# A two-layer diffusion trunk with 64 experts: gates by ScalarE's own sigmoid functions, a second set of PSUM banks in the mixing stage, and the experts' hidden rows turned on VectorE

## The chip, the cores and the metric

The kernel runs on one core of a Trainium2 chip. Its engines are named as the profile names them: PE (TensorE, matmuls; PEld is its weight load), DVE (VectorE), ACT (ScalarE), POOL (GpSimd) and SP (SyncE, which issues most transfers). The metric is the device time of one execution in microseconds; less is better.

## The reference, cut to what matters

Two layers work on 1024 tokens of 1024 numbers. Each has a token mixer (attention in layer 0, a Fourier transform in layer 1), a normalisation, and a mixture of experts:

```python
def post_norm(x, y, g, b):
    z = DEEPNORM_ALPHA * x + y
    return _normalize(z, LN_EPS) * g + b

def moe_ffn(tok, router_w, router_bias, w_gate, w_up, w_down, s_gate, s_up, s_down):
    scores = jax.nn.sigmoid(tok @ router_w)            # 64 experts
    sel = scores + router_bias
    ...                                                # the best 4 of 8 groups, in them the best 8 experts
    wts = wts / jnp.sum(wts, axis=-1, keepdims=True) * ROUTED_SCALE
    ...                                                # the rows of an expert together, in blocks
    def body(y, b):
        xb = x_pad[rows]
        hb = jax.nn.silu(xb @ w_gate[e]) * (xb @ w_up[e])      # hidden width EXPERT_FF = 256
        return y.at[rows].add((hb @ w_down[e]) * wb[:, None]), None
    ...
    shared = (jax.nn.silu(tok @ s_gate) * (tok @ s_up)) @ s_down
    return y[:T] + shared
```

`silu(a)` is `a * sigmoid(a)`. All numbers are fp32.

## The kernel before, in words

Every stage is a block of five programs, one for each engine, that meet at semaphores; each engine does its own row of work in the order in which the code issues it. Nothing is moved by a scheduler. Two stages of each layer are touched.

`mix` takes the tokens in eight tiles of 128. For tile `t`, PE's `mixed(t)` makes the mixer's output (eight matmuls for each half of the 1024 columns, L1308) in the two PSUM banks `psY`; DVE's `norms(t)` reads them (L320 is its first instruction), normalises the tile twice, and writes the tile `u`; `turn_blocks` turns it by 32x32 blocks and ACT's `move_u` (L1239) puts the blocks in their places, so that PE can multiply from it. `gate_up` and `down` are the shared expert, `score` the router's logits. DVE's `hidden(t)` makes the hidden rows of the shared expert from ACT's `exp(-a)`: add one, reciprocal, times `a`, times the up half. PE's `turn_h` turns them. Behind the last tile DVE computes the routing, in between the last four calls of `hidden`; the router's scores go through the same exponential, add and reciprocal.

`experts` takes the routed rows in 71 blocks of 128 rows for each layer (the tables UNITS and ORDER fix how many units of 32 rows an expert has and which follows which) and then one or more blocks for what did not fit. A block belongs to one expert or is cut between two, and then in pieces of 64 or 32 rows, which PE runs side by side. Per block `b`: POOL gathers the rows (L1529); DVE turns 32x32 blocks of them (L1600), ACT copies the blocks to their places (L1749, sixteen copies); PE multiplies with the gate and up weights (L1828); ACT makes `exp(-a)` (L1761); DVE's `hidden` makes the hidden rows (L1605 to L1609); PE's `turn_hidden` turns them with two transposes into the PSUM bank `psH` (L1850); ACT copies them to `hT` (L1766); PE multiplies with the down weights (L1862); DVE's `weigh` scales the result (L1638), and POOL adds it to memory by an indirect transfer (L1541), one at a time. Further instructions find the indices of the block four further on (L1564 on DVE, L1796 on PE, L1579 to L1587 on DVE).

The order on PE is written so that the turn of block `b-1` stands inside the gate/up matmuls of block `b`:

```python
gate_up(b, par, range(SPLIT))        # SPLIT = 5 of 8
turn_hidden(b - 1, 1 - par)
gate_up(b, par, range(SPLIT, KT))
...
down(b - 1)
```

On DVE a block is: one-hot rows of block `b+4`, `turn_blocks(b+2)`, `hidden(b)`, `indices(b+4)`, `targets(b-1)`, `weigh(b-1)`. SP loads three weight tensors of 1 MB for each expert into a ring of four places, `ring` (two of them lie in the older tensors `wide_t` and `wide_w`, and the trace calls them so); a place is loaded again when the expert four before has been used.

Of the kernel before, what the change touches and what calls it, by code (L numbers as in the profile page):

```python
# [17 lines left out]
ALU = mybir.AluOpType  # L18
# [4 lines left out]
P = 128  # L23
# [179 lines left out]
def trunk(nc, A, out):  # L203
# [9 lines left out]
    with ExitStack() as whole:  # L213
# [762 lines left out]
        def mix(layer, src, w, logits, place, moving, ids, skey, slots, small,  # L976
# [3 lines left out]
            with ExitStack() as ctx:  # L980
# [8 lines left out]
                e = sb("sh_e", [P, FF])  # L989
                hid = sb("sh_h", [P, FF])  # L990
# [41 lines left out]
                psD = ps("mixD", [P, 2, 512])  # L1032
                psP, psC = psY[:, 0], psY[:, 1, 0:2 * E].rearrange("p (a e) -> p a e", a=2)
# [15 lines left out]
                with nc.Block(no_gpsimd_drain=True) as block:  # L1049
# [42 lines left out]
                    def _(dve):  # L1092
                        tt, ts = dve.tensor_tensor, dve.tensor_scalar

                        def norms(t):
# [4 lines left out]
                            link(post_norm(dve, link, r, psY[:].rearrange("p a b -> p (a b)"), z, xs, xs, gate1, lnp, 2 * t + 1))  # L1100
# [12 lines left out]
                        def hidden(t):  # L1113
                            link = Links(dve, hown, t * 3)
# [24 lines left out]
                        link(ts(sc, sc, 1.0, None, ALU.add))  # L1139
                        link(dve.reciprocal(sc, sc))  # L1140
# [91 lines left out]
                    def _(act):  # L1232
                        def move_u(t):
# [50 lines left out]
                        act.activation(sc, logits[:], ACT.Exp, scale=-1.0).then_inc(sc_done, 1)  # L1284
# [17 lines left out]
                    def _(pe):  # L1302
                        def mixed(t):
                            if t >= 1:
                                pe.wait_ge(own, 9 * (t - 1) + 1)
                            for c in range(2):
                                for k in range(KT):
                                    last = pe.matmul(psY[:, c], src[:, k, t * P:(t + 1) * P], w[:, k, c * 512:(c + 1) * 512],  # L1308
                                                     start=k == 0, stop=k == KT - 1)
# [99 lines left out]
        def experts(layer, place, moving, ids, skey, ring, slots, small, w_in, wd_in, load_in, load_down, expert, spent,  # L1409
# [7 lines left out]
            with ExitStack() as ctx:  # L1417
# [7 lines left out]
                e = sb("ex_e", [P, FF])  # L1425
                hid = sb("ex_h", [P, 2, FF])
                hT = sb("ex_hT", [P, FF])
# [11 lines left out]
                psI, psH = ps("exI", [P, 512]), ps("exH", [P, 512])  # L1439
# [4 lines left out]
                H_mm, hT_done, d_mm, y_done, out_idx = (sem(n) for n in ("H_mm", "ex_hT_done", "ex_d_mm", "ex_y_done", "out_idx"))  # L1444
                h_own, all_added = sem("ex_h_own"), sem("all_added")
# [4 lines left out]
                HAND, AHEAD, SPLIT, Q = 2, 4, 5, P // UNIT  # L1450
# [26 lines left out]
                with nc.Block(no_gpsimd_drain=True) as block:  # L1477
# [81 lines left out]
                    def _(dve):  # L1559
# [42 lines left out]
                        def hidden(b, par, lag):  # L1602
                            link = Links(dve, h_own, b * 3)
# [8 lines left out]

                        def hidden_over(b, i):
                            link = Links(dve, h_own, b * 3)
                            dve.wait_ge(e_done, b + 1)
                            link(dve.tensor_scalar(e[:], e[:], 1.0, None, ALU.add))
                            link(dve.reciprocal(e[:], e[:]))
                            link(dve.tensor_tensor(e[:], psG[GP][:, 0], e[:], ALU.mult))
                            dve.wait_ge(g_mm, b + 1)
                            dve.wait_ge(H_mm, b)  # L1620
# [89 lines left out]
                        hidden(0, 0, 2)  # L1710
                        for b in range(1, T):
# [10 lines left out]
                            hidden(b, par, 2)  # L1722
# [8 lines left out]
                        with dve.Fori(0, blocks(dve)) as i:  # L1731
                            onehot_over(T + 1 + i, i + 1, 1)
                            hidden_over(T + i, i)
                            indices(T + 1 + i, GP, 1)
# [6 lines left out]
                    def _(act):  # L1741
                        def move(b, par):
# [29 lines left out]
                        for b in range(1, T):  # L1772
                            turned(b - 1)
# [5 lines left out]
                        turned(T - 1)  # L1779
                        act.wait_ge(table_in, 16)  # L1780
                        with act.Fori(0, blocks(act)) as i:
                            act.wait_ge(gate_mm, i + 1)
                            act.wait_ge(h_done, T + i)
                            act.activation(e[:], psG[GP][:, 0], ACT.Exp, scale=-1.0).then_inc(e_done, 1)
                            turned(T + i)
# [3 lines left out]
                    def _(pe):  # L1789
# [29 lines left out]
                        def gate_up(b, par, some):  # L1819
                            if some[0] == 0:  # L1820
                                for s, _, _, _, _ in turns[b]:
                                    if first[s] == b:
                                        pe.wait_ge(w_in[s % RING], 32 * (s // RING + 1))
                                columns_ready(pe, b)
                                after(pe, h_done, b, 2)
# [604 lines left out]
```

## Time and profile before

| | |
|---|---|
| time, median of 3 runs | 2809.39 us (2807.58 to 2810.41) |
| profiled execution | 2809.19 us, span 2807.3 us, granted clock of TensorE 0.983 |
| PE busy | 2681.7 us, 96% of the span, 13994 matmuls |
| DVE busy | 1872.4 us, 67% |
| ACT busy | 1415.9 us, 50% |
| POOL busy | 504.2 us, 18% |
| moved by DMA | 705.64 MB, mean 251 GB/s |

Two stretches of some 800 us each, 750 to 1570 us and 1930 to 2760 us of the span, are the stage `experts` of the two layers; the stages `mix` stand before them, from about 520 and 1700 us. Busy times of an engine say how much it has to do, not whether another waits for it; that is in the waits and in the order of time.

### The profile page before, as it was taken

What the parts mean: (1) busy time and instruction counts of PE and PEld (TensorE: products, weight loads), DVE (VectorE), ACT (ScalarE), POOL (GpSimd) and SP (SyncE); (2) the same over time, 40 slices, a digit from 0 to 9 for tenths busy, and PEclk for the clock granted to TensorE, in tenths of its full rate; (3) what the DMA queues carried; (4) which work ended last, traced back from release to release, by engine and by line L of the source; (5) the groups of instructions that cost most, each with busy time, mean ns of one, the idle gap of its engine ahead of it and who ended that gap; (6) DMA issues with size and microseconds to landing.
All of it is one profiled execution on the core that took longest, in us unless ns stands there. A gap on an engine that the chain in (4) does not pass through costs nothing. (4 is left out here: it accounts for less than half of the span.)

```text
span 2807.3 us, 40611 instructions
## 1 busy us (share of the span) xinstructions
PE 2681.7 (96%) x13994; PEld 1210.3 (43%) x13995; DVE 1872.4 (67%) x3463; ACT 1415.9 (50%) x3310; POOL 504.2 (18%) x404
## 2 busy tenths in 40 slices
PE   7999999999899999999999798997999999999996
PEld 2444666445333443434434374443433334333332
DVE  4996666576667666667666645766676667666656
ACT  1113666343166666666666242322666666666651
POOL 0000000110022222222222211100222222222222
PEclk9999999999999999999999999998999999999998
DMA  9777400201499999999999722016999999998996
GB/s 367 259 267 206 156 16 9 81 30 48 193 352 340 334 309 344 353 351 337 369 333 344 224 98 88 30 53 266 324 301 354 305 376 347 341 376 290 323 349 209
DMA packets 147094, 705.64 MB, mean 251 GB/s; under 512 B 18987, under 2 KB 24363, under 8 KB 94665
## 3 DMA queue, kind: packets, MB, share of 16 engines
q1 hardware_dynamic: 104252, 556.14, 50.7%
q0 software_dynamic: 42336, 144.81, 20.8%
q8 instruction: 113, 1.85, 0.3%
q10 hardware_dynamic: 304, 2.11, 0.2%
q14 instruction: 89, 0.73, 0.1%
HBM read 597.50 MB, written 114.84 MB: 254 GB/s over the span
## 5 line engine op out<-in xcount | busy, mean ns | idle before, releaser
L1749 ACT ACTIVATE xT<-xt_blocks 32x256 f32<-32x256 f32 x2208 | 913.8, 414 | 43.1 <-DVE xt_blocks L1600 15.5
L1828 PE MATMUL exG<-ring,xT 128*32 128x512 f32 (+2 forms) x2352 | 699.7, 597 | 3.1 <-DMA ring<-in_exp_w_up_dram 3.0
L1828 PEld LDWEIGHTS exG<-ring,xT 128*32 128x32 f32 (+2 forms) x2352 | 231.5, 140 | 308.5 <-issue 304.6
L1862 PE MATMUL exD<-ring,ex_hT 128*32 128x512 f32 (+2 forms) x1176 | 355.6, 605 | 2.4 <-DVE wide_w L1638 2.4
L1828 PE MATMUL exG<-wide_w,xT 128*32 128x512 f32 (+2 forms) x1072 | 330.5, 599 | 1.5 <-DMA ring<-in_exp_w_up_dram 1.5
L1605 DVE TENSOR_SCALAR ex_e<-ex_e 128x256 f32<-128x256 f32 x142 | 42.2, 297 | 426.5 <-ACT ex_e L1761 415.2
L1541 POOL DMA_INDIRECT y_scratch<-wide_w,idx_out x142 | 232.2, 1635 | 523.2 <-DMA y_scratch<-wide_w,idx_out 446.0
L1828 PE MATMUL exG<-wide_t,xT 128*32 128x512 f32 (+2 forms) x1024 | 322.4, 599 | 1.8 <-DVE xT L1594 1.8
L1529 POOL DMA_INDIRECT wide_t<-u_scratch,idx x144 | 150.1, 1042 | 742.7 <-DVEq L1589 611.8
L1606 DVE RECIPROCAL ex_e<-ex_e 128x256 f32<-128x256 f32 x142 | 248.9, 1753 | 4.8
L1308 PE MATMUL mixY<-wide_w,wide_t 128*128 128x512 f32 x512 | 226.1, 600 | 13.1 <-DVE mod L320 6.8
L1761 ACT ACTIVATE ex_e<-exG 128x256 f32<-128x256 f32 x142 | 54.5, 384 | 314.7 <-PE exG L1828 312.4
L1638 DVE SCALAR_TENSOR_TENSOR wide_w<-exD,w_all,mod 128x1024 f32<-128x1024 f32 x142 | 182.3, 1284 | 10.6 <-PE exD L1862 9.6
L1600 DVE STREAM_TRANSPOSE xt_blocks<-wide_t 128x1024 f32<-128x1024 f32 x138 | 171.8, 1245 | 26.1 <-ACT xT L1749 16.4
L1564 DVE TENSOR_TENSOR mod<-place,slots 128x1024 bf16<-128x1024 f32 (+3 forms) x196 | 174.1, 912 | 4.5 <-PEq L234 3.6
L1862 PEld LDWEIGHTS exD<-ring,ex_hT 128*32 128x32 f32 (+2 forms) x1176 | 116.1, 141 | 128.9 <-issue 128.0
L1862 PE MATMUL exD<-wide_w,ex_hT 128*32 128x512 f32 (+2 forms) x536 | 164.2, 597 | 0.0
L1828 PEld LDWEIGHTS exG<-wide_w,xT 128*32 128x32 f32 (+2 forms) x1072 | 103.5, 136 | 140.2 <-issue 140.2
L793 DVE TENSOR_REDUCE mx<-pair 128x1 f32<-128x640 f32 (+1 forms) x128 | 100.6, 787 | 94.4 <-PE pair L921 94.4
L1862 PE MATMUL exD<-wide_t,ex_hT 128*32 128x512 f32 (+2 forms) x512 | 162.1, 601 | 0.0
L1766 ACT ACTIVATE ex_hT<-exH 128x256 f32<-128x256 f32 x144 | 55.3, 384 | 210.6 <-PE exH L1850 210.6
L1239 ACT ACTIVATE u2T<-mod 32x256 f32<-32x256 f32 x224 | 92.7, 414 | 125.6 <-DVE mod L1111 123.0
(367 smaller groups left out, 3483.7 us busy)
## 6 DMA issues: line engine op xcount, KB each, us to landing
ring<-in_exp_w_gate_dram SPq DMA_DIRECT2D x64, 1024.0 KB
ring<-in_exp_w_up_dram SPq DMA_DIRECT2D x64, 1024.0 KB
ring<-in_exp_w_down_dram SPq DMA_DIRECT2D x64, 1024.0 KB
wide_t<-in_exp_w_gate_dram SPq DMA_DIRECT2D x34, 1024.0 KB
wide_t<-in_exp_w_up_dram SPq DMA_DIRECT2D x34, 1024.0 KB
wide_t<-in_exp_w_down_dram SPq DMA_DIRECT2D x34, 1024.0 KB
wide_w<-in_exp_w_gate_dram SPq DMA_DIRECT2D x32, 1024.0 KB
wide_w<-in_exp_w_up_dram SPq DMA_DIRECT2D x32, 1024.0 KB
```

Of the source, the lines that this page charges most:

```text
L793: dve.tensor_reduce(mx[:, p % 2, j:j + 1], halves_of(p, pair[p % 2])[j], AX, ALU.max).then_inc(own, 1)
L1239: last = act.activation(uT[m * UNIT:(m + 1) * UNIT, t % DEEP, :, a * UNIT:(a + 1) * UNIT], parts[a * UNIT:(a + 1) * UNIT, m], ACT.Copy)
L1308: last = pe.matmul(psY[:, c], src[:, k, t * P:(t + 1) * P], w[:, k, c * 512:(c + 1) * 512], start=k == 0, stop=k == KT - 1)
L1529: pool.indirect_dma_start(out=xg[:, par], out_offset=None, in_=u_dram, in_offset=bass.IndirectOffsetOnAxis(ap=idx[:, par:par + 1], axis=0) ...
L1541: pool.indirect_dma_start(out=y_dram[layer], out_offset=bass.IndirectOffsetOnAxis(ap=idx_out[:, par:par + 1], axis=0), in_=yo[:, par], in_ ...
L1564: last = dve.tensor_tensor(hot[:, par, :, at:at + n], place[:, :, r:r + 1].to_broadcast([P, NT, n]), slots[:, start:start + n].unsqueeze(1 ...
L1600: dve.transpose(xt[:], xg[:, par]).then_inc(blocks_done, 1)
L1606: link(dve.reciprocal(e[:], e[:]))
L1638: dve.scalar_tensor_tensor(out=yo[:, par], in0=psD[:].rearrange("p a b -> p (a b)"), scalar=w_all[:, ds(b, 1)], in1=gate2, op0=ALU.mult, o ...
L1749: last = act.activation(xT[m * UNIT:(m + 1) * UNIT, par, :, a * UNIT:(a + 1) * UNIT], parts[a * UNIT:(a + 1) * UNIT, m], ACT.Copy)
L1828: last = pe.matmul(psG[par][p:p + m], xT[:, par, k, p:p + m], ring[s % RING][:, 0:2, k * FF:(k + 1) * FF], start=k == 0, stop=k == KT - 1)
L1862: last = pe.matmul(psD[p:p + m, c], hT[:, k * P + p:k * P + p + m], ring[s % RING][:, 2, k * D + c * 512:k * D + (c + 1) * 512], start=k = ...
```

## The change

Four things are changed.

The gates. In `mix` ACT makes the sigmoid itself (`ACT.Sigmoid`), for the shared expert and for the router's scores; DVE's add and reciprocal go, the product with `a` stays. In `experts` ACT makes `silu(a)` (`ACT.Silu`), and of DVE's four instructions only the last product stays. At the start of each of the two stages ACT uses the function once on one column.

The banks. `mixed(t)` writes `psY` for even tiles and the two banks of `psT` for odd ones, and waits for DVE's reading of tile `t-2` instead of `t-1`.

The turn. DVE's new `spread` turns the hidden rows with sixteen transposes, each of a 32x32 block of both halves of the 256 columns, straight to their places in `hT`, which now has two places. PE's `turn_hidden`, the bank `psH`, ACT's copy and the semaphores between them go, and the gate/up matmuls of a block stand together.

The waits. `hidden` of a block waits for the turn of the block two before, `spread` for the `down` that last read its place.

```diff
+mixed_in = [psY[:], psT[:].rearrange("p (a k) c -> p a (k c)", a=2)]
 # mix, DVE
-link(ts(e[:], e[:], 1.0, None, ALU.add))
-link(dve.reciprocal(e[:], e[:]))
 link(tt(e[:], psG[:, 0], e[:], ALU.mult))
...
-link(ts(sc, sc, 1.0, None, ALU.add))
-link(dve.reciprocal(sc, sc))
 # mix, ACT
+act.activation(first_use[:], ones[:, 0:1], ACT.Sigmoid)
...
-act.activation(e[:], psG[:, 0], ACT.Exp, scale=-1.0).then_inc(e_done, 1)
+act.activation(e[:], psG[:, 0], ACT.Sigmoid).then_inc(e_done, 1)
 # mix, PE
-if t >= 1:
-    pe.wait_ge(own, 9 * (t - 1) + 1)
+if t >= 2:
+    pe.wait_ge(own, 9 * (t - 2) + 1)
 # experts, DVE
+def hidden(b, par):
     dve.wait_ge(e_done, b + 1)
-    link(dve.tensor_scalar(e[:], e[:], 1.0, None, ALU.add))
-    link(dve.reciprocal(e[:], e[:]))
-    link(dve.tensor_tensor(e[:], psG[par][:, 0], e[:], ALU.mult))
-    after(dve, H_mm, b, lag)
+    at_least(dve, hT_done, b - 1)
     dve.tensor_tensor(hid[:, par]..., e[:]..., psG[par][:, 1]..., ALU.mult).then_inc(h_done, 1)
+def spread(b, par, free):
+    dve.wait_ge(h_done, b + 1)
+    at_least(dve, d_mm, free)
+    for a in range(Q):
+        for m in range(Q):
+            last = dve.transpose(
+                hT[m * UNIT:(m + 1) * UNIT, par].rearrange("p (k t) -> p k t", k=FK)[:, :, a * UNIT:(a + 1) * UNIT],
+                hid[a * UNIT:(a + 1) * UNIT, par].rearrange("t (k p) -> t k p", k=FK)[:, :, m * UNIT:(m + 1) * UNIT])
+    last.then_inc(hT_done, 1)
...
-hidden(b, par, 2)
+hidden(b, par)
+spread(b, par, b)
 # experts, ACT
-act.activation(e[:], psG[par][:, 0], ACT.Exp, scale=-1.0).then_inc(e_done, 1)
-def turned(b):
-    act.wait_ge(H_mm, b + 1)
-    act.wait_ge(d_mm, b + 1)
-    act.activation(hT[:], psH[:, 0:FF], ACT.Copy).then_inc(hT_done, 1)
+act.activation(e[:], psG[par][:, 0], ACT.Silu).then_inc(e_done, 1)
 # experts, PE
-gate_up(b, par, range(SPLIT))
-turn_hidden(b - 1, 1 - par)
-gate_up(b, par, range(SPLIT, KT))
+gate_up(b, par)
```

On PE, in the loop of `experts`, three blocks stood so before (`exG` are the gate/up matmuls, `exH` the turn, `exI` the indices, `exD` the down matmuls):

```order
L1828 MATMUL exG_9<-ring,xT 128x512 x5
L1850 MATMUL exH<-ident,ex_h 128x128 x2
L1828 MATMUL exG_9<-ring,xT 128x512 x3
L1796 MATMUL exI<-moving,mod 128x6 x8
L1862 MATMUL exD<-ring,ex_hT 32x512 x16
L1828 MATMUL exG_9<-ring,xT 128x512 x5
L1850 MATMUL exH<-ident,ex_h 128x128 x2
L1828 MATMUL exG_9<-ring,xT 128x512 x3
L1796 MATMUL exI<-moving,mod 32x6 x32
L1862 MATMUL exD<-ring,ex_hT 128x512 x4
```

and stand so in the changed kernel:

```order
L1828 MATMUL exG_9<-ring,xT 128x512 x8
L1797 MATMUL exI<-moving,mod 128x6 x8
L1854 MATMUL exD<-ring,ex_hT 32x512 x16
L1828 MATMUL exG_9<-ring,xT 128x512 x8
L1797 MATMUL exI<-moving,mod 32x6 x32
L1854 MATMUL exD<-ring,ex_hT 128x512 x4
```

The turn is gone and the eight matmuls of a block are one run; the indices and the down matmuls keep their places.

On DVE a block of the same loop was, from the turn of the gathered rows to the scaling of the block before (`ex_e` the gate, `ex_h` the hidden rows, `wide_w` the scaled output):

```order
L1600 STREAM_TRANSPOSE xt_blocks<-wide_t 128x1024
L1605 TENSOR_SCALAR ex_e<-ex_e 128x256
L1606 RECIPROCAL ex_e<-ex_e 128x256
L1607 TENSOR_TENSOR ex_e<-exG_9,ex_e 128x256
L1609 TENSOR_TENSOR ex_h<-ex_e,exG_9 128x128x2
L1579 COPY pick<-exI 128x6
```

and is now

```order
L1601 STREAM_TRANSPOSE xt_blocks<-wide_t 128x1024
L1606 TENSOR_TENSOR ex_h<-ex_e,exG_9 128x128x2
L1616 STREAM_TRANSPOSE ex_hT<-ex_h 32x2x32 x16
L1580 COPY pick<-exI 128x6
L1581 TENSOR_REDUCE w_all<-pick 128x1
```

Three instructions of 256 columns went, and sixteen of 32 partitions and 64 columns came, behind the product and ahead of the indices.

On PE in `mix`, the first tiles of a layer (the piece of the difference, with - before and + now):

```order
-L1308 MATMUL mixY<-wide_w,wide_t 128x512 x48
+L1308 MATMUL mixY<-wide_w,wide_t 128x512 x16
+L1308 MATMUL mixT<-wide_w,wide_t 128x512 x16
+L1308 MATMUL mixY<-wide_w,wide_t 128x512 x16
 L1336 MATMUL mixR<-w_router,u2T 128x64 x8
-L1308 MATMUL mixY<-wide_w,wide_t 128x512 x16
+L1308 MATMUL mixT<-wide_w,wide_t 128x512 x16
 L1336 MATMUL mixR<-w_router,u2T 128x64 x8
```

The order is the same; every second tile goes to the other pair of banks.

## Rows read from the trace of the kernel before

**Rows 1.** Stages: busy us of each engine, count, granted clock, DMA share, GB/s

```profile
770.00:1540.00 770.00, 766.37 (x4406) 299.73 (x4405) 526.14 (x1003) 508.46 (x1239) 179.59 (x136) 1.00 0.98 344
1960.00:2730.00 770.00, 763.54 (x4412) 298.51 (x4412) 523.53 (x1000) 502.55 (x1225) 181.59 (x135) 1.00 0.97 337
1330.00:1400.00 70.00, 70.00 (x438) 28.41 (x431) 49.11 (x98) 47.89 (x117) 16.65 (x13) 1.00 1.03 373
```

**Rows 2.** Waits: engine and line, released by; us in total, times, longest

```profile
PE exG L1828 <- DMA ring<-in_exp_w_up_dram: 4.6, 2, 3.0
```

**Rows 3.** PE in order of time, one block: start us, us, line, tiles, count

```profile
1209.32 4.45 PE L1828 MATMUL exG<-wide_t,xT 128*128 128x512 f32 x10
1213.61 0.38 PE L1850 MATMUL exH<-ident,ex_h 128*128 128x128 f32 x2
1213.83 2.74 PE L1828 MATMUL exG<-wide_t,xT 128*128 128x512 f32 x6
...
1216.68 3.65 PE L1862 MATMUL exD<-ring,ex_hT 128*64 128x512 f32 x16
1220.26 4.56 PE L1828 MATMUL exG<-wide_t,xT 128*128 128x512 f32 x10
```

**Rows 4.** DVE in order of time, same block; in brackets the wait before

```profile
1206.12 0.29 DVE L1605 TENSOR_SCALAR ex_e<-ex_e 128x256 f32<-128x256 f32 x1 [3.21 <-ACT ex_e L1761]
...
1208.23 0.42 DVE L1607 TENSOR_TENSOR ex_e<-exG,ex_e 128x256 f32<-128x256 f32 x1
1208.69 0.61 DVE L1609 TENSOR_TENSOR ex_h<-ex_e,exG 128x256 f32<-128x256 f32 x1
...
1210.41 1.28 DVE L1638 SCALAR_TENSOR_TENSOR wide_w<-exD,w_all,mod 128x1024 f32<-128x1024 f32 x1
...
1217.02 0.29 DVE L1605 TENSOR_SCALAR ex_e<-ex_e 128x256 f32<-128x256 f32 x1 [2.77 <-ACT ex_e L1761]
```

**Rows 5.** PE in order of time, first tiles of the mixing stage, layer 0

```profile
520.84 13.97 PE L1308 MATMUL mixY<-wide_w,wide_t 128*128 128x512 f32 x32 [1.74 <-PEq L234]
536.20 14.00 PE L1308 MATMUL mixY<-wide_w,wide_t 128*128 128x512 f32 x32 [1.39 <-DVE mod L320]
551.69 13.97 PE L1308 MATMUL mixY<-wide_w,wide_t 128*128 128x512 f32 x32 [1.49 <-DVE mod L320]
...
567.89 14.00 PE L1308 MATMUL mixY<-wide_w,wide_t 128*128 128x512 f32 x32 [0.50 <-DVE mod L320]
```

**Rows 6.** PE in order of time, routing part, waits for hidden rows

```profile
700.21 0.44 PE L1322 MATMUL mixR<-ident,sh_h 128*128 128x128 f32 x2 [0.71 <-DVE sh_h L1120]
...
711.28 0.44 PE L1322 MATMUL mixR<-ident,sh_h 128*128 128x128 f32 x2 [0.32 <-DVE sh_h L1120]
...
723.81 0.44 PE L1322 MATMUL mixR<-ident,sh_h 128*128 128x128 f32 x2 [1.33 <-DVE sh_h L1120]
```

**Rows 7.** PE in order of time, a block cut in pieces of 32

```profile
817.82 0.61 PE L1828 MATMUL exG<-wide_t,xT 128*32 128x512 f32 x3
...
818.73 0.63 PE L1828 MATMUL exG<-wide_t,xT 128*32 128x512 f32 x3
```

**Rows 8.** ACT in order of time, start of the program

```profile
0.72 1.28 ACT L580 ACT_TABLE_LOAD   x1 [0.72 <-PEq L2420]
```

**Rows 9.** Groups of instructions: line, form, count; busy us, mean ns; idle before

```profile
L1749 ACT ACTIVATE xT<-xt_blocks 32x256 f32<-32x256 f32 x2208 | 913.8, 414 | 43.1 <-DVE xt_blocks L1600 15.5
...
L1600 DVE STREAM_TRANSPOSE xt_blocks<-wide_t 128x1024 f32<-128x1024 f32 x138 | 171.8, 1245 | 26.1 <-ACT xT L1749 16.4 <-DMA wide_t<-u_scratch,idx 4.2 <-issue 0.5
```

**Rows 10.** DVE in order of time, routing part

```profile
712.26 1.11 DVE L1166 MAX8 wide_w<-wide_w 128x8 f32<-128x64 f32 x8
```

**Rows 11.** DVE in order of time, second tile of the mixing stage

```profile
550.32 1.23 DVE L320 TENSOR_TENSOR mod<-mixY,mod 128x1024 f32<-128x1024 f32 x1 [0.96 <-PE mixY L1308]
```

**Rows 12.** POOL in order of time, issues of accumulating transfers, layer 1

```profile
2257.57 1.59 POOL L1541 DMA_INDIRECT y_scratch<-wide_w,idx_out  x1 [4.01 <-DMA y_scratch<-wide_w,idx_out]
...
2337.91 1.59 POOL L1541 DMA_INDIRECT y_scratch<-wide_w,idx_out  x1 [6.59 <-DMA y_scratch<-wide_w,idx_out]
```

More of the change, by code:

```diff
@@ L989, in mix @@
                 e = sb("sh_e", [P, FF])
+                first_use = sb("sh_first_use", [P, 1])
                 hid = sb("sh_h", [P, FF])
@@ L1283, in _ @@
                         act.wait_ge(l_done, NT)
-                        act.activation(sc, logits[:], ACT.Exp, scale=-1.0).then_inc(sc_done, 1)
+                        act.activation(sc, logits[:], ACT.Sigmoid).then_inc(sc_done, 1)
                         gates(a)
@@ L1709, in _ @@
                         indices(4, 0, 2)
-                        hidden(0, 0, 2)
+                        hidden(0, 0)
+                        spread(0, 0, 0)
                         for b in range(1, T):
@@ L1741, in _ @@
                     def _(act):
+                        act.activation(first_use[:], ones[:, 0:1], ACT.Silu)
                         def move(b, par):
@@ L1783, in _ @@
                             act.wait_ge(h_done, T + i)
-                            act.activation(e[:], psG[GP][:, 0], ACT.Exp, scale=-1.0).then_inc(e_done, 1)
-                            turned(T + i)
+                            act.activation(e[:], psG[GP][:, 0], ACT.Silu).then_inc(e_done, 1)
                             rows(T + 1 + i, GP, 1)
@@ L1817, in turn_rows, with gate_up @@
                             last.then_inc(X_mm, 1)
[L1819 to L1825, printed above, removed]
-                            for k in some:
+                        def gate_up(b, par):
+                            for s, _, _, _, _ in turns[b]:
+                                if first[s] == b:
+                                    pe.wait_ge(w_in[s % RING], 32 * (s // RING + 1))
+                            columns_ready(pe, b)
+                            after(pe, h_done, b, 2)
+                            for k in range(KT):
                                 for s, _, p, m in pieces(turns[b]):
@@ L1829, in gate_up @@
                                                      start=k == 0, stop=k == KT - 1)
-                            if some[-1] == KT - 1:
-                                last.then_inc(g_mm, 1)
+                            last.then_inc(g_mm, 1)
                         def gate_up_over(b, i):
@@ L1844, in gate_up_over @@
                             last.then_inc(g_mm, 1)
-                        def turn_hidden(b, par):
-                            pe.wait_ge(h_done, b + 1)
-                            after(pe, hT_done, b, 1)
-                            for k in range(FK):
-                                last = pe.transpose(psH[:, k * P:(k + 1) * P], hid[:, par, k * P:(k + 1) * P], ident[:])
-                            last.then_inc(H_mm, 1)
                         def down(b):
@@ L1861, in down @@
                                     for s, _, p, m in pieces(turns[b]):
-                                        last = pe.matmul(psD[p:p + m, c], hT[:, k * P + p:k * P + p + m],
+                                        last = pe.matmul(psD[p:p + m, c], hT[:, b % 2, k * P + p:k * P + p + m],
                                                          ring[s % RING][:, 2, k * D + c * 512:k * D + (c + 1) * 512],
@@ L1872, in down_over @@
                                 for k in range(FK):
-                                    last = pe.matmul(psD[:, c], hT[:, k * P:(k + 1) * P],
+                                    last = pe.matmul(psD[:, c], hT[:, GP, k * P:(k + 1) * P],
                                                      ring[E % RING][:, 2, k * D + c * 512:k * D + (c + 1) * 512],
@@ L1883, in _ @@
                         index(2, 0)
-                        gate_up(0, 0, range(KT))
+                        gate_up(0, 0)
                         turn_rows(1, 1, 16)
```

30 lines of the change are left out of this document (11 added, 19 removed).

## The prediction

> **What bounds the kernel now.** I read the stages first: busy time and memory traffic of the two stretches in which the experts run [rows 1]. They take 770 us each of the 2807.3 us span, and in both PE is busy for all but 3.6 and 6.5 us, at the full granted clock (1.00, the 2.4 GHz level). DVE has 526 of 770 us to do, ACT 508. DMA shows a share of 0.98 and 0.97, so two resources look full there, and the question is which of them ends each block.
>
> The waits of PE answer it [rows 2]: in the whole run its gate and up matmuls (L1828) wait for a load of expert weights twice, 4.6 us in all. The loads keep ahead of PE, so PE's own row of work sets the pace. One block in order of time [rows 3] shows what that row is: ten gate/up matmuls (the trace counts each of the program's twice), the two small transposes of the block before (L1850), six more, the index matmuls, the down matmuls, and the next block starts 10.94 us after this one. Nothing stands between them but the instructions themselves; what is taken out of PE's row moves everything behind it forward.
>
> DVE in the same block [rows 4] waits 2.77 us for ACT's exponential and then does four instructions for the gate: add, reciprocal, two products. Its result is needed late: `down` of a block comes only after the next block's gate/up matmuls, which take 7 us. So DVE's work is hidden, with 2.77 us to spare in a block.
>
> In the stage that mixes and routes the tokens (`mix`) PE waits between the first tiles [rows 5], because one pair of PSUM banks (`psY`) holds a tile's result until DVE has read it, and later three times for DVE's hidden rows [rows 6].
>
> **The change, part by part.** The sum is made against the profiled execution, 2809.19 us with a span of 2807.3 us; the median of the three timed runs is 2809.39 us, so no correction is due.
>
> (1) The two transposes leave PE. In a block of one expert the matmuls stand 0.429 us apart (1209.32 to 1213.61 for ten). The transposes begin at 1213.61 and the next matmul at 1213.83, so the pair costs 0.22 us [rows 3]. Where a block is cut into pieces of 32 rows that run side by side, the last set begins at 817.82 and the next after the transposes at 818.73 [rows 7]: 0.91 us, less one regular distance of 0.43, leaves 0.48 us. I take that for the blocks cut in two pieces of 64 as well. The tables UNITS and ORDER give, over both layers, 84 blocks of the first kind and 56 cut ones after a first block: 84 x 0.22 + 56 x 0.48 = 18.5 + 26.9 = 45.4 us. All of it lies on PE, which ends the blocks. The last block of each layer also loses its pair; what follows it is a chain of accumulating transfers that PE does not pace, and I count nothing.
>
> (2) ACT loses a copy of the turned rows from PSUM, and its Exp becomes Silu over the same 128x256; it has 3 us a block to spare, so nothing. Each stage begins with one function on a single column, so that the table of the function is loaded there; the order of the instructions shows five table loads where there was one, none of them inside a loop. They fall while ACT waits for its first tile. Nothing; if all four new ones stood on the path, 4 x 1.28 = 5 us by the one load that the trace shows [rows 8].
>
> (3) DVE loses add, reciprocal and one product, 1206.12 to 1208.69 = 2.57 us, and gains sixteen transposes of 32 partitions x 64 elements. The trace has no such transpose, so bounds. Below: the stream transpose that is there takes 1.245 us for 1024 columns [rows 9], 0.078 us for 64 without any fixed part, 16 x 0.078 = 1.2 us. Above: ACT's copies of 32 partitions x 256 columns, 0.414 us each [rows 9], another engine and four times the columns, 6.6 us. Between them, eight independent MAX8 over 64 columns took 1.11 us [rows 10], 0.139 us each, 2.2 us for sixteen. That row is the nearest in engine and columns; with a little for the strides I take 2.4 us. DVE's block then has 10.90 - 2.77 - 2.57 = 5.56 us of other work [rows 4] and 8.0 with the transposes, against 10.7 us of PE: hidden. Behind the sixteen stand, in DVE's row, the indices of a later block, the targets and `weigh` of the block before, whose end lets `down` go on. `weigh` now ends at 1211.69 [rows 4] and the `down` that waits for it starts at 1216.68 [rows 3], so five microseconds of delay would be needed before PE feels it. The cover is gone when the sixteen take more than 10.7 - 5.56 = 5.1 us, 0.32 us each.
>
> What DVE's row says of the fixed cost of a small instruction can be set against the Trainium skill (VectorE: DVE Perf Modes, section on the TRN2 errata): a fixed term of about 150 cycles for every instruction, which many small tiles pay each time. By that page an estimate for the sixteen is 16 x 214 cycles at 0.96 GHz = 3.6 us, not 2.4. It speaks against the change; the forecast's sum stays as it is, since 3.6 is under 5.1.
>
> (4) `mix` alternates between two pairs of banks. PE's tiles begin at 520.84, 536.20 and 551.69; a tile's 32 matmuls at 0.43 us take 13.8 us [rows 5], so 15.36 - 13.8 = 1.56 and 15.49 - 13.8 = 1.69 us go. Before the fourth tile, where router matmuls stand between, the wait is 0.50 us, with the same surplus for the restart some 0.67. DVE waits 0.96 us for the second tile [rows 11], 15.4 us after the first, so its round takes 14.4 us: it falls 0.6 us behind on each of two tiles, which the second pair of banks covers, and catches up when router and gate matmuls lengthen PE's round. 3.9 us a layer.
>
> (5) In the routing part DVE loses an add and a reciprocal for each hidden tile (2.1 us by the same two in [rows 4]) and a longer pair for the router's scores. There PE waits three times for hidden rows, 0.71 + 0.32 + 1.33 = 2.4 us [rows 6]; each ends earlier by more than its wait. The rest of DVE's gain is behind PE's matmuls. 2.4 us a layer; with (4) 6.3, and 12.6 us for both layers, since the second runs the same code.
>
> (6) Given back. A faster PE asks for the weights and the accumulating transfers sooner. In a dense stretch the adds of the rows to memory already fall behind: seven of them from 2257.57 to 2337.91 take 11.48 us each, and POOL's wait before one grows from 4.01 to 6.59 us [rows 12]; they catch up later. Where PE waits for a load today [rows 2], the microseconds won in the blocks just before are lost again: for two such places and as many new ones some 15 blocks at 0.32 us (45.4 over 142), 5 us.
>
> Sum: 2809.2 - 45.4 - 12.6 + 5 = 2756 us.
>
> **Rivals.** First, memory is the bound behind PE. For it: shares of 0.98 and 0.97, and the adds that slip. If a share of 1.00 were the end, the expert stretches could shrink by 2 and 3% of 770 us, 39 us together, less than the 45 only by a little; but the slipping adds say that dense stretches have nothing at all. If half of the 45 us comes back as waits for `ring`, the time is 2809 - 12.6 - 23 = 2774; if all does, 2797. Against it: one stretch of 70 us moved 373 GB/s where the means are 344 and 337 [rows 1], so the same share holds 8% more traffic. The Trainium skill says the same of the measure (Perfetto Trace Analysis, Identifying the Most-Contended Engine): occupancy of the sixteen DMA engines misleads and HBM traffic should be read. The trace agrees, 0.97 to 1.03 beside 337 to 373 GB/s.
>
> Second, on the other side: DVE becomes the bound in the expert loop. It decides once sixteen transposes take over 5.1 us, and the kernel is slower than before from 10.90 - 5.56 + 0.1 = 5.4 us, 0.34 us each (the 0.1 is 12.6 us over 142 blocks). At the upper bound of 6.6 us a block takes 12.16 us, 1.26 more than now: 142 x 1.26 = 179, and 2809 - 13 + 179 = 2975 us. For it: each instruction is tiny, turns its columns by strides, and the smallest transposes are not in the trace. Against it: the independent MAX8 of 64 columns cost 0.139 us each.
>
> Third, the change does not do what it says: the loads of function tables fall into the loop. The order of ACT excludes it.
>
> **How the numbers follow.** The forecast, 2756, gets 0.80; its own range is 2744 (nothing given back, and up to 7 us more where PE's restarts after the small transposes or the last block's turn count) to 2766. Memory gets 0.14, DVE 0.04, and 0.02 for something that cancels the gain. The range for eight in ten runs from 2744 to 2776, into the middle of the memory case. A difference under 0.2%, 5.6 us, cannot be told from none. Faster: 0.80 + 0.13 = 0.93; same 0.03; slower 0.04.
>
> **What would show it.** In the changed profile the gate/up matmuls of a block should follow one another 0.43 us apart through all sixteen, a one-expert block should take 10.7 us, and its cut ones 0.48 us less than now. Sixteen stream transposes should take 2 to 3.6 us between DVE's product and the copy of the indices, and DVE should still wait for ACT before its product. The first tiles of `mix` should start 13.8 us apart. The memory rival shows as waits of L1828 for `ring` well above 4.6 us and a traffic above 344 GB/s without a shorter stage; the DVE rival as PE waiting for `ex_hT`. The forecast is wrong if the expert stretches do not shorten by about 20 us each.

## The result: 2790.57 us, a gain of 0.8% where 1.9% was forecast

The changed kernel takes 2790.57 us (median of 5 runs, 2781.24 to 2792.05), the kernel before 2810.25 us beside it: ratio 0.9923, 95% interval 0.9906 to 0.994. Faster, but by 20 us and not by 53: the time lies above the range. The profiled execution took 2790.57 us, span 2788.7 us.

**Where the microseconds went.** I cut both traces at the same events: first and last matmul of the 71 blocks of each layer.

```
                                        before     after   difference
start to first gate matmul, layer 0      753.6     746.3      -7.3
71 blocks, layer 0                       804.9     797.8      -7.1
between the two block stages             375.2     370.6      -4.6
71 blocks, layer 1                       811.5     804.4      -7.1
last down matmul of the blocks to end     62.1      69.6      +7.5
```

The mixing stage gave what was forecast. The expert stages, from which 45 us were to come, gave 14, and the parts behind them cost some 10 (the -4.6 holds the second mixing stage, a gain of 7 or more, and the loss behind layer 0).

The transposes did leave PE as forecast. PE of the changed kernel in order of time (start, us, line, tiles, count; the last row is cut by the window), a one-expert block near that of [rows 3]:

```profile
1222.51 7.03 PE L1828 MATMUL exG<-ring,xT 128*128 128x512 f32 x16
1229.38 0.34 PE L1797 MATMUL exI<-moving,mod 128*128 128x6 bf16 x8
...
1233.22 1.55 PE L1828 MATMUL exG<-ring,xT 128*128 128x512 f32 x3
```

Sixteen gate/up matmuls are one run, and the next block starts after 10.71 us. Set side by side, the 138 distances from block to block fall into two kinds. Most are shorter than before by 0.22 us (one expert) or 0.51 us (cut), where 0.22 and 0.48 were forecast. In 26 the distance is longer than before, 20.2 us together, where 8 were to be won. These 26 are most of the result: 3.0 us lie in the two blocks in which DVE also makes the table of what did not fit (the overflow table), 4.0 in two blocks of layer 1 for which weights came late, 13 in the rest. Besides, the last block of each layer, up to its last down matmul, is longer by 3.9 and 1.2 us.

The waits of PE in the changed kernel (released by; us, times, longest), beside [rows 2]:

```profile
PE exI L1797 <- DVE mod L1565: 31.0, 23, 5.3
...
PE exG L1828 <- DMA ring<-in_exp_w_up_dram: 5.2, 1, 5.2
...
PE exD L1865 <- issue: 4.7, 1, 4.7
PE exD L1865 <- DVE ex_hT L1616: 4.7, 1, 4.7
```

The waits for weights have hardly grown. The index matmuls now wait 31.0 us for DVE's one-hot rows (`mod`); before it was 12.7 us in 4 waits. DVE's own waits say why it is late:

```profile
DVE idx_out L1649 <- DMA y_scratch<-wide_w,idx_out: 58.2, 44, 5.4
DVE xt_blocks L1601 <- DMA wide_t<-u_scratch,idx: 49.9, 46, 2.5
```

Before, these two were 1.0 and 4.2 us: DVE now stands 58 us for accumulating adds and 50 us for gathered rows. It still waits for ACT before its product, but in 86 blocks and for 121.2 us, where it was 133 blocks and 415.2 us. One long block, layer 0: DVE in order of time, with the wait before in brackets,

```profile
1387.05 3.97 DVE L1616 STREAM_TRANSPOSE ex_hT<-ex_h 32x64 f32<-32x64 f32 x16
1391.06 0.17 DVE L1580 COPY pick<-exI 128x6 f32<-128x6 f32 x1
...
1395.33 0.16 DVE L1649 SCALAR_TENSOR_TENSOR idx_out<-idx_all,e_small 128x1 uint32<-128x1 f32 x1 [3.28 <-DMA y_scratch<-wide_w,idx_out]
1395.42 1.28 DVE L1642 SCALAR_TENSOR_TENSOR wide_w<-exD,w_all,mod 128x1024 f32<-128x1024 f32 x1
1396.62 1.22 DVE L1565 TENSOR_TENSOR mod<-place,slots 128x1024 bf16<-128x1024 f32 x1
1397.76 1.24 DVE L1601 STREAM_TRANSPOSE xt_blocks<-wide_t 128x1024 f32<-128x1024 f32 x1
1398.92 0.56 DVE L1606 TENSOR_TENSOR ex_h<-ex_e,exG 128x256 f32<-128x256 f32 x1
```

then PE, then POOL's adds:

```profile
1397.89 0.35 PE L1797 MATMUL exI<-moving,mod 128*128 128x6 bf16 x8 [2.07 <-DVE mod L1565]
```

```profile
1384.25 1.92 POOL L1542 DMA_INDIRECT y_scratch<-wide_w,idx_out  x1 [9.57 <-DVE wide_w L1642]
...
1396.10 1.58 POOL L1542 DMA_INDIRECT y_scratch<-wide_w,idx_out  x1 [8.60 <-DVE idx_out L1649]
1397.99 1.03 POOL L1530 DMA_INDIRECT wide_t<-u_scratch,idx  x1 [0.30 <-issue]
1407.95 1.59 POOL L1542 DMA_INDIRECT y_scratch<-wide_w,idx_out  x1 [8.93 <-DVE idx_out L1649]
```

Read it from below. The adds go one at a time and are here 11.85 us apart, while PE wants 10.7. (The profile puts POOL's 8.60 us down to `idx_out`; by the code this add uses older targets, and it waits for the same landing as DVE at 1395.33.) The two buffers of the scaled rows fill, and DVE has to wait 3.28 us at the targets until one is free. In DVE's row the scaling, the one-hot rows, the next turn and the next product stand behind that wait; the product comes straight behind the turn, with no wait for ACT, so nothing is left of the 2.77 us of [rows 4]. PE needs the one-hot rows and stops. Before the change they were ready well ahead:

```profile
1211.61 1.22 DVE L1564 TENSOR_TENSOR mod<-place,slots 128x1024 bf16<-128x1024 f32 x1
```

```profile
1216.40 0.34 PE L1796 MATMUL exI<-moving,mod 128*128 128x6 bf16 x8
```

That is 3.57 us from their end to their use, in the block of [rows 3] and [rows 4]. Over layer 0 the median of this lead is 3.75 us before and 1.76 us after the change.

The late gathers are in good part the same thing. A gather stands behind an add in POOL's row, here 0.30 us behind it, and so a late add makes it late too. In layer 0, 32 gathers of the changed kernel go out straight behind an add; before, 65 waited for their indices first.

The chain that ended last shows the same in layer 1:

```profile
2258.96 10.28 DMA y_scratch<-wide_w,idx_out
2270.03 11.38 DMA y_scratch<-wide_w,idx_out
2282.20 10.27 DMA y_scratch<-wide_w,idx_out
```

From 2220.81 to 2511.46 us its longest pieces are adds; the view gives them 10.7% of the whole span, and 90.4% of the stretch from 2215 to 2525 us.

DMA's share and traffic in the two stretches that answer [rows 1] are what they were, 0.98 and 345 GB/s, 0.97 and 338 (columns as there):

```profile
760.00:1530.00 770.00, 755.28 (x4344) 292.50 (x4344) 625.94 (x1924) 483.27 (x1173) 181.51 (x137) 1.00 0.98 345
1940.00:2710.00 770.00, 750.71 (x4305) 292.89 (x4307) 618.19 (x1898) 475.90 (x1155) 180.97 (x135) 0.99 0.97 338
```

Behind the loop, the block for rows that did not fit lies open: nothing runs beside its turn. PE there, layer 0, before and after:

```profile
1561.96 3.62 PE L1842 MATMUL exG<-wide_t,xT 128*128 128x256 f32 x16
1565.42 0.34 PE L1805 MATMUL exI<-moving,mod 128*128 x8
1566.33 0.44 PE L1850 MATMUL exH<-ident,ex_h 128*128 128x128 f32 x2 [0.57 <-DVE ex_h L1621]
1567.29 3.67 PE L1873 MATMUL exD<-wide_t,ex_hT 128*128 128x512 f32 x8 [0.52 <-issue]
```

```profile
1547.60 3.62 PE L1841 MATMUL exG<-wide_t,xT 128*128 128x256 f32 x16
1551.06 0.34 PE L1806 MATMUL exI<-moving,mod 128*128 x8
1556.12 5.87 PE L1865 MATMUL exD<-wide_t,ex_hT 128*128 128x512 f32 x8 [4.73 <-issue]
```

From the end of the gate matmuls to the end of the down matmuls it is 5.4 us before and 10.8 us after; in layer 1, 5.4 and 10.3. Part of that is PE's clock: the eight down matmuls take 5.87 us and not 3.67, after 4.73 us of standing, at a granted clock of 0.54 from 1556 to 1561 us.

In `mix` the tiles of [rows 5] now begin 13.81 and 13.74 us apart, without a wait:

```profile
519.65 13.97 PE L1308 MATMUL mixY<-wide_w,wide_t 128*128 128x512 f32 x32 [1.74 <-PEq L234]
533.46 13.90 PE L1308 MATMUL mixT<-wide_w,wide_t 128*128 128x512 f32 x32
547.20 13.90 PE L1308 MATMUL mixY<-wide_w,wide_t 128*128 128x512 f32 x32
```

### The profile page after: what moved, and what is told of

The parts are those of the page before. It is cut to its first block and busy times, and to the rows that moved or that the text cites. A ratio compares the mean times of both kernels' runs of the same rounds, so it can differ in the third digit from the quotient of the medians.

```text
span 2788.7 us, 41585 instructions
## 1 busy us (share of the span) xinstructions
PE 2642.1 (95%) x13706; PEld 1192.6 (43%) x13707; DVE 2028.7 (73%) x5299; ACT 1365.7 (49%) x3174; POOL 503.8 (18%) x404
## 5 line engine op out<-in xcount | busy, mean ns | idle before, releaser
L1828 PE MATMUL exG<-ring,xT 128*32 128x512 f32 (+2 forms) x2352 | 682.8, 596 | 7.8 <-DMA ring<-in_exp_w_up_dram 5.2
L1616 DVE STREAM_TRANSPOSE ex_hT<-ex_h 32x64 f32<-32x64 f32 x2304 | 543.5, 236 | 34.6
L1828 PEld LDWEIGHTS exG<-ring,xT 128*32 128x32 f32 (+2 forms) x2352 | 240.5, 141 | 350.4 <-issue 344.3
L1828 PE MATMUL exG<-wide_w,xT 128*32 128x512 f32 (+2 forms) x1072 | 319.2, 595 | 1.4 <-issue 1.4
L1828 PE MATMUL exG<-wide_t,xT 128*32 128x512 f32 (+2 forms) x1024 | 315.6, 599 | 3.0 <-DVE xT L1595 2.5
L1606 DVE TENSOR_TENSOR ex_h<-ex_e,exG 128x256 f32<-128x256 f32 x142 | 85.0, 599 | 126.8 <-ACT ex_e L1770 121.2
L1828 PEld LDWEIGHTS exG<-wide_t,xT 128*32 128x32 f32 (+2 forms) x1024 | 104.7, 137 | 124.4 <-issue 122.3
L313 POOL TENSOR_TENSOR rstd<-var,halves 128x1 f32<-128x1 f32 x42 | 63.0, 1500 | 439.7 <-DVE var L299 439.7
```

Source lines behind the costliest of these rows:

```text
L1606: dve.tensor_tensor(hid[:, par].rearrange("t (k p) -> t p k", k=FK), e[:].rearrange("t (p k) -> t p k", k=FK), psG[par][:, 1].rearrange("t ...
L1616: last = dve.transpose(hT[m * UNIT:(m + 1) * UNIT, par].rearrange("p (k t) -> p k t", k=FK)[:, :, a * UNIT:(a + 1) * UNIT], hid[a * UNIT:( ...
L1828: last = pe.matmul(psG[par][p:p + m], xT[:, par, k, p:p + m], ring[s % RING][:, 0:2, k * FF:(k + 1) * FF], start=k == 0, stop=k == KT - 1)
```

## The experiments

Theory M: late adds, gathers and loads at full traffic take back what PE won. Theory D: the sixteen transposes took DVE's slack. Some experiments leave work out. In these the second layer gets other rows and sends other tokens to its experts, so more blocks run behind the loops (38 to 41 loads of gate weights into `wide_t` where there were 34) and the whole time says nothing; I read their 71 blocks of layer 0, whose tables are fixed. That I had not foreseen when I wrote the expectations for the lighter loads and for half the transposes, which speak of whole times. The stage times are of one profiled execution each; how far they can vary is seen below, at the run that changes nothing in the loops. All together:

```
kernel                                      71 blocks, layer 0    whole time, ratio to before
before                                            804.9           1
changed                                           797.8           0.9923 [0.9906, 0.9940]
mixing stage alone                                805.6           0.9948 [0.9931, 0.9964]
changed, PE's turn put back                       804.6           0.9929 [0.9912, 0.9945]
lighter loads, before                             807.0           (not read)
lighter loads, changed                            787.2           (not read)
half the transposes                               782.4           (not read)
half of each add                                  787.1           (not read)
indices ahead of the transposes                   796.7           0.9902 [0.9879, 0.9925]
PE's turn behind the loop only                    797.5           0.9908 [0.9891, 0.9925]
DVE's other order                                 792.4           0.9883 [0.9862, 0.9904]
other order, PE behind the loop, table spread     789.6           0.9845 [0.9827, 0.9863]
the same with two chains of adds                  784.9           0.9813 [0.9792, 0.9833]
```

**The mixing stage alone** (the changed `mix`, the experts as before).

> The kernel before with only the mixing stage changed (sigmoid on ScalarE there, alternating banks); the experts as they were. My account: the stage before the first expert block came 7.3 us earlier in the trace of the changed kernel, and the second layer runs the same code, so 12.6 to 14.6 us are won here: about 2796 us, ratio 0.995. Rival (the gain of the mixing stage is lost again in the experts, whose loads of weights bind): 2804 to 2810 us. If this comes out right, the experts' part of the change is worth only the remaining 6 us or so, of 45 that PE no longer spends.

2794.34 us, 14 us less than the 2808.56 beside it. The mixing stage holds most of the gain.

**PE's turn put back** in the changed kernel:

```diff
-spread(b, par, b)                          # DVE
+turn_hidden(b - 1, 1 - par)                # PE, two transposes; ACT copies
 act.activation(e[:], psG[par][:, 0], ACT.Silu)
```

> The changed kernel with PE's turn put back: the mixing stage and ScalarE's silu as changed, so DVE has 2.57 us less in each block than before and no sixteen transposes, but PE keeps its two transposes and ACT its copy. PE's row paces the blocks, so DVE's relief should be worth nothing here: 2794 us as with the mixing stage alone, and no block longer than before except where weights are late. If DVE's relief alone moved the time (DVE in truth paced the loop before), 2780 us or less.

2789.58 us: with or without the turn on DVE the kernel takes the same time, within the intervals. That is the hardest finding against my forecast: 47 us less on PE and nothing won. By stages, the turn on DVE wins 6.8 and 6.5 us in the two loops (797.8 and 804.4 against 804.6 and 810.9) and loses as much behind them. Against the mixing stage alone (805.6 and 810.9) the loops are all but the same, as expected. The block in which DVE makes the overflow table is shorter, 15.4 and 15.1 us for 17.3 and 17.4, but the stages as a whole are shorter by 1.0 us in layer 0 alone. The intervals of the two whole times overlap, and the 5 us between them are not explained.

**Lighter loads, on both kernels.**

```diff
-load_in(sp, ex, s % RING)
+load_in(sp, ex, s % RING, KT * FF // 2)    # half of up; load_down the same
```

> The kernel before, but of every expert from the fifth on only half of the up weights and half of the down weights are loaded (2 MB in place of 3; the rest of the place keeps what it had, so the numbers are not the reference's). PE was paced by its own row before, and waited 4.6 us for weights: I expect 2805 us, little change (2795 to 2809). If PE was in truth held by memory, more than 20 us would go.

> The changed kernel with the same lighter loads. Theory M (the transposes' 45 us are really won on PE, and some 28 us are given back because gathers, accumulating adds and loads come late at full traffic): with a third of the weight bytes gone, the distance to the lighter kernel before should grow from 20 us to about 45, so about 2760 us. Theory D (the sixteen transposes stand in DVE's row ahead of indices and weigh, 1.4 us later than before, and use up DVE's slack whatever the traffic): the distance stays at 20 to 28 us, so 2777 to 2785 us.

The blocks of layer 0 take 807.0 us with the old turn, no less than at full traffic, and 787.2 us with the new: the change is worth 19.8 us there, against 7.1 at full traffic and 22.7 forecast. Theory M holds this far.

**Half the transposes** (with `hT` set to zero once, ahead of the loop).

```diff
-for m in range(Q):
+for m in range(0, Q, 2):
```

> The changed kernel with only eight of the sixteen transposes in each turn (half of the hidden rows are never turned, so the numbers are not the reference's): DVE has 2 us less in each block, at full traffic. Theory D: the blocks in which PE waits for DVE's one-hot rows go, some 15 to 17 us, and 2 x 2 us in the two blocks behind the loops, where the turn lies open: about 2770 us. Theory M: only those 4 us and 1 to 2 us in the block with the overflow table: about 2785 us.

782.4 us at full traffic, all that was forecast for these blocks: theory D holds as well. (In layer 1, with its other rows, the same edit leaves 794.8 us, where half of each add, below, leaves 787.3.) The adds are as late as ever; DVE just before the place of the long block above:

```profile
1392.21 1.98 DVE L1616 STREAM_TRANSPOSE ex_hT<-ex_h 32x64 f32<-32x64 f32 x8
...
1396.71 0.16 DVE L1649 SCALAR_TENSOR_TENSOR idx_out<-idx_all,e_small 128x1 uint32<-128x1 f32 x1 [1.51 <-DMA y_scratch<-wide_w,idx_out]
...
1402.41 0.63 DVE L1606 TENSOR_TENSOR ex_h<-ex_e,exG 128x256 f32<-128x256 f32 x1 [0.74 <-ACT ex_e L1771]
```

In layer 0 DVE waits 28.8 us for adds, against 26.4 in the changed kernel, and still has time to wait for ACT. So the two theories are no rivals: the delay comes from the adds, and whether PE feels it is a matter of DVE's slack.

**Half of each add**, with weights and gathers at full size.

```diff
-out=y_dram[layer], ..., in_=yo[:, par]
+out=y_dram[layer].rearrange('r (h d) -> (r h) d', d=n), ..., in_=yo[:, par, 0:n]    # n = 512
```

> The changed kernel, but in the loop each accumulating add carries only the first half of the columns (so the numbers are not the reference's, and the second layer routes other tokens; only the expert blocks of layer 0 are to be read). Weights and gathers keep their full size. If the adds, one behind the other at 11.2 to 11.5 us where memory is full, are what comes late, the long blocks of layer 0 go and its stage takes about 785 us in place of 797.8. If the gathers or the weights are, it stays above 794.

787.1 us, from a single run: the long blocks are gone, but for the one with the overflow table (19.1 us). POOL's waits for an add to land fall in that stage from 155.7 us, and the 240.6 that the profile puts down to `idx_out`, to

```profile
POOL y_scratch L1542 <- DMA y_scratch<-wide_w,idx_out: 32.8, 15, 10.6
```

DVE's waits for gathers fall with them, from 28.7 to 1.3 us, though no gather was touched. Half of each add also means less traffic; the run does not tell the two apart.

**Indices ahead of the transposes**, a change of order alone.

```diff
 hidden(b, par)
+indices(b + AHEAD, par, 2)
 spread(b, par, b)
-indices(b + AHEAD, par, 2)
```

> The changed kernel with one step moved: on DVE the indices of block b+4 stand ahead of the sixteen transposes, so each gather can be asked for 4 us earlier; the scaling of the rows and the adds stay where they were. If the late gathers (DVE waits for them 46 times, 50 us) are what makes DVE late, half of the blocks in which PE waits for one-hot rows go: about 2782 us. If the accumulating adds are (DVE waits for them 44 times, 58 us), nothing changes: 2789 to 2792 us.

2782.87 us, as the gather theory said; but layer 0 has 796.7, DVE's waits for gathers fall to 31.2 us only, and the interval overlaps that of the changed kernel. By its time the run does not settle it. The trace shows a limit: in layer 0, 29 gathers still go out straight behind an add, so earlier indices cannot hasten them.

**PE's turn behind the loop only.**

```diff
-spread(T + i, GP, T + 1 + i)                                # DVE, behind the loop
+pe.transpose(psX[:, k], hid[:, GP, k * P:(k + 1) * P], ident[:])    # twice; ACT copies
```

> The changed kernel, but in the blocks behind the loop (the rows that did not fit) PE turns the hidden rows into a free PSUM bank and ScalarE copies them, as in the kernel before; the 71 blocks of the loop keep the sixteen transposes. In the trace of the changed kernel PE stands 4.7 us there, behind the product and the sixteen, and then runs its eight matmuls in 5.4 us where they took 3.7 before. Expected: 3 us for the turn and 1.7 us for the matmuls, in both layers, 9 us: about 2782 us. Rival (the accumulating adds pace this part, and the turn lies beside them): 2789 to 2791 us.

2782.37 us, 8 us less than the changed kernel by the medians and 4 by the two ratios. The 71 blocks stay in layer 0 (797.5 us); in layer 1 they take 800.1 where the changed kernel had 804.4, which this edit does not touch: so much can the stage vary from one execution to the next. Behind the loops its trace has 5.0 and 2.9 us less. In layer 0 the down matmuls are at full speed again:

```profile
1551.86 0.44 PE L1900 MATMUL exX<-ident,ex_h 128*128 128x128 f32 x2 [0.67 <-DVE ex_h L1625]
1552.90 3.67 PE L1867 MATMUL exD<-wide_t,ex_hT 128*128 128x512 f32 x8 [0.60 <-issue]
```

The intervals overlap at their ends; the rows are the better evidence.

**DVE's other order**, the same instructions.

```diff
-onehot(b + AHEAD); turn_blocks(b + 2); hidden(b); spread(b); indices(b + AHEAD); targets(b - 1); weigh(b - 1)
+hidden(b); turn_blocks(b + 2); indices(b + AHEAD); spread(b); onehot(b + AHEAD + 1); targets(b - 1); weigh(b - 1)
```

> The changed kernel with DVE's row in another order, the same work: product, 32x32 turn of the gathered rows, indices, sixteen transposes, one-hot rows of the block five further on, targets, scaling. A gather may now come 3.7 us later before it holds DVE, and a late add no longer holds the one-hot rows for which PE waits. Theory (PE's saving is lost because DVE, with one microsecond to spare, hands small delays of gathers and adds to PE): PE's waits for one-hot rows fall from 28 us to the 13 of the kernel before, about 2774 us. Rival (memory throughput alone: what is late stays late): PE waits for the scaled rows or for the turned rows in place of the one-hot rows, 2786 to 2792 us.

2779.72 us, 6 more than expected. The one-hot rows are on time, as the theory said; but a new wait came, for the scaled rows, where PE had waited 5.8 us:

```profile
PE exD L1856 <- DVE wide_w L1642: 16.0, 17, 3.8
PE exI L1799 <- DVE mod L1565: 14.1, 5, 3.6
```

The order recovers 11 us of the two stages, 5.4 in layer 0 and 5.9 in layer 1, the latter not far above what that stage varies by. That the rest waits for adds whatever the order is not shown by this run alone.

**Both, and the overflow table spread over nine blocks.**

> The two edits together (PE's turn in the blocks behind the loop, DVE's row in the other order), and the 25 instructions for the overflow table spread over nine blocks in place of one. If the three places of loss are separate, their gains add: 2774 - 9 - 4 = 2761 us. If memory throughput bounds what is left, 2775 us or more.

2765.67 us: the gains add to within 5 us.

**Two chains of adds**, on top of that: the rows of `y` lie in two tensors of 512 columns, and each half waits for its own.

```diff
-at_least(pool, added, b * 16)
-pool.indirect_dma_start(out=y_dram[layer], ..., in_=yo[:, par], ...)
+for h in range(2):
+    at_least(pool, added[h], b * 16)
+    pool.indirect_dma_start(out=y_dram[layer][h], ..., in_=yo[:, par, h * 512:(h + 1) * 512], ...)
```

> The kernel with PE's turn behind the loop, DVE's other order and the spread overflow table, and each accumulating add cut into two of half the columns, into two tensors in memory, so that each half waits only for its own half of the block before; the bytes are the same, the packets half as long. If the length of the chain (one add at a time) is what makes adds late, the long blocks that are left go: about 2755 us (2765.67 less some 5 us in each layer). If what binds is the throughput of the transfers, it stays at 2762 to 2770 us or gets worse by the smaller packets.

2755.76 us, ratio 0.9813 [0.9792, 0.9833]: the best version, by the two ratios 1.1% below the changed kernel. Its slowest run is faster than the fastest of the version before it. The bytes are the same and the transfers twice as many, so where time was won the length of the chain had cost it, not the traffic. The trace has it in layer 0 (789.6 to 784.9 us) and behind the last loop (68.5 to 63.6); the 71 blocks of layer 1, in which DVE's waits for adds were already down to 2.9 us, stay at 791.6 and 792.7, against what I expected. POOL at the place of the long block, now two adds and a gather in a block:

```profile
1389.05 1.57 POOL L1548 DMA_INDIRECT y_scratch<-wide_w,idx_out  x1 [1.75 <-DMA y_scratch<-wide_w,idx_out]
1390.93 1.07 POOL L1535 DMA_INDIRECT wide_t<-u_scratch,idx  x1 [0.30 <-issue]
1393.92 1.59 POOL L1548 DMA_INDIRECT y_scratch<-wide_w,idx_out  x1 [1.92 <-DMA y_scratch<-wide_w,idx_out]
1395.81 1.57 POOL L1548 DMA_INDIRECT y_scratch<-wide_w,idx_out  x1 [0.30 <-issue]
```

## Why the prediction was wrong, step by step

**(1) PE's two transposes** were right: 0.22 us in [rows 3], and 0.51 for 0.48 in the cut blocks. But "I count nothing" for what follows the last block failed: the turn lies open behind the loop, +10.3 us in the trace, and 4 to 8 us by the run that put PE's turn back there. Already in the last block of the loop PE waits 2.9 us for scaled rows that stand behind the sixteen in DVE's row, where it was 1.25 and 1.13.

**(2) ACT at nothing** holds: the four new table loads are 1.28 us each and outside the loops.

**(3) The sixteen transposes** take 3.98 us, 0.25 each, not 2.4. The MAX8 of [rows 10] was the wrong neighbour; my upper bound of 6.6 held. The Trainium skill (VectorE: DVE Perf Modes, section on the TRN2 errata), with its fixed term, gives the estimate of 3.6 us that stood beside my sum; the trace is nearer to it. I called DVE hidden below 5.1 us, and alone it is: 9.5 of 10.7. What failed is "so five microseconds of delay would be needed before PE feels it", in two ways. I measured the cover at the scaling and its `down`, and left out the one-hot rows that stand behind the scaling in DVE's row: PE needed those 3.57 us after they were ready, not five, and in the changed kernel the median is 1.76. And I priced the cover against DVE's own work alone; but DVE also takes up late adds and gathers, and in the long block above one add takes 3.28 us. The 2.77 us that DVE waited for ACT would have taken up such a delay. Also, the block with the overflow table fills DVE's row by itself; it went from 16.1 and 17.3 to 17.8 and 18.7 us.

**(4), (5) The mixing stage** was right: 12.6 us forecast, 14 measured.

**(6) Given back** is the term that decided: 5 us forecast, 33 measured in the loops (47 less 14): 20 in the 26 longer distances, 8 that were not won there, 5 in the last blocks. I had the row, adds 11.48 us apart and POOL's wait growing [rows 12], and read it with the words "they catch up later". They did as long as blocks took 11.2 us in the mean. At 10.7 to 10.9 a chain of adds that go 11.3 us apart, the median in layer 0 before and after, is the longer row, and I should have compared the two numbers. I put the price on waits for `ring`, the wrong place: those went from 4.6 to 5.2 us, though weights held one stretch of layer 1 (two blocks 4 us longer, below).

**The rivals.** "Memory is the bound behind PE" came nearest (2774 to 2797), but not by waits for weights: those hardly grew, share and traffic stayed, and cutting the same bytes into two chains won time in layer 0. Traffic has its part all the same, since with lighter loads the adds are in time. "DVE becomes the bound" did not happen by DVE's work alone. What happened is half of each: a chain of transfers that is too slow in the dense stretches (11.48 and 11.85 us apart, for blocks of 10.7), and an engine in between that had lost its slack.

**Left open**: how much of the 11 us of the other order belongs to gathers and how much to adds; what two chains would give in the changed kernel without the other edits, which was not run; and why an add takes 10 to 12 us where memory is full and about 7 where it is not (2714.55, 2721.46 and 2728.83 us, POOL's adds at the end of layer 1). Its bytes alone do not set it: from issue to landing the median in layer 0 is 10.5 us for a whole add, 9.5 for half of one, and 10.0 and 10.8 for the two halves side by side.

## What to carry to other kernels

An engine's idle time beside the bound is a buffer: before filling it, look at what it absorbs, above all waits of transfers that stand ahead of work for the bounding engine. When the bounding row gets shorter, set its new period against the period of every serial chain, transfers that wait for one another included. Work moved off an engine in a loop is not hidden in the first and last rounds; price those by themselves.

## What the runs showed of the hardware

Small transposes are dear: sixteen of 32 partitions and 64 columns took 3.98 us, eight 1.98, while one of 128 partitions and 1024 columns, four times the elements of the sixteen, took 1.24 us. And a stop of PE costs more than its length. In layer 1 PE stood 5.23 us for weights, and the next sixteen matmuls took 9.37 us, those of the block after 7.03:

```profile
2095.32 9.37 PE L1828 MATMUL exG<-ring,xT 128*128 128x512 f32 x16 [5.23 <-DMA ring<-in_exp_w_up_dram]
...
2108.25 7.03 PE L1828 MATMUL exG<-ring,xT 128*128 128x512 f32 x16
```

The granted clock (the third column from the right) fell below full speed in between:

```profile
2096.00:2104.00 8.00, 8.00 (x15) 3.29 (x14) 0.14 (x1) 0.00 (x0) 1.58 (x1) 0.76 1.02 408
2108.00:2115.00 7.00, 7.00 (x17) 2.96 (x17) 6.25 (x18) 3.83 (x10) 3.01 (x2) 1.00 1.01 427
```

An average of 0.76 lies between the two levels, 1.2 and 2.4 GHz: PE ran part of these matmuls at the lower one. The same is seen behind the loop, at 0.54, after 4.73 us of standing:

```profile
1556.00:1561.00 5.00, 4.88 (x7) 2.07 (x8) 3.04 (x14) 0.00 (x0) 1.06 (x1) 0.54 1.00 404
```
